# Hybrid decoder trunk: middle stage's tile outputs transposed by DMA instead of TensorE, and the seam's loads split in three

## What was changed

ScalarE issues one DMA transpose a tile, from `on` to a new SBUF buffer `onT` (two of them, each with its own semaphore); TensorE transposes only the keys, and `finish` reads `onT`. The last `finish(31)` moves behind the first late products of `pass_P`. The norm writes `on` with its heads in another order, as the one transpose of the whole tile wants it. In the last unit projection G2 moves from step 2 to step 3, and the attention's pairs 28 to 31 move forward on ScalarE and GpSimd. SyncE loads `hu_first` in three pieces: chunks 0 to 7 once pair 29 is done, chunks 12 to 15, and chunks 8 to 11 behind the last store of `ua`; the first gate product waits for the first piece alone.

```diff
@@ -774,7 +774,9 @@
-    return [w for w in WINDOWS[t] if u < 7 or w[0] != "M"] if u < 8 else []
+    if u == 7 and t > 1:
+        return [[("K", 1), ("G", 0), ("G", 1)], [("G", 2), ("G", 3)]][t - 2]
+    return WINDOWS[t] if u < 8 else []
@@ -805,27 +807,26 @@
     powg = sb(st_, "powg", [128, 2, 4], F32)
-    outs_turned = lambda n: ps[0 if n >= 26 else 7][:, 0:256].bitcast(BF16)
-    keys_turned = lambda n: ps[0 if n >= 28 else 7][:, 256:384].bitcast(BF16)
+    outs_turned = [sb(st_, "onT%d" % i, [128, 4, 128], BF16) for i in range(2)]
+    keys_turned = ps[7][:, 256:384].bitcast(BF16)
...
-    hu0_in = signal("G_hu0_in")
+    hu0_in, u0_in = signal("G_hu0_in"), signal("G_u0_in")
     p_in = [signal("G_p_in%d" % i) for i in range(4)]
...
     o_sq, o_sum, o_eps, o_rs, o_n = signal("G_o_sq"), signal("G_o_sum"), signal("G_o_eps"), signal("G_o_rs"), signal("G_o_n")
-    o_turn, ub_done = signal("G_o_turn"), signal("G_ub_done")
+    o_turn, ub_done = [signal("G_o_turn%d" % i) for i in range(2)], signal("G_ub_done")
     bank = {}
@@ -940,21 +941,10 @@
-        def turn_o(n):
-            tp = outs_turned(n)
-            for h in range(4):
-                ins = pe.transpose(out=tp[:, 128 * h:128 * h + 128], in_=on[n % 2][:, place(h), :], identity=ident[:])
-            ins.then_inc(*o_turn.mark(n))
-
-        def turns(n):
-
-            if n > 0:
-                pe.wait_ge(*o_n.at(n - 1))
-            hold(0 if n >= 27 else 7, *([k_tok.at(n + 1)] if n < 31 else []), *([ub_done.at(n - 1)] if n > 0 else []))
-            if n < 31:
-                turn_k(n + 1)
-            if n > 0:
-                turn_o(n - 1)
+        def turn_next(n):
+
+            hold(7, k_tok.at(n))
+            turn_k(n)
@@ -973,7 +963,7 @@
                 if n >= 0:
-                    turns(n - 1)
+                    turn_next(n)
                 for w in todo[1:-1]:
@@ -988,9 +978,6 @@
                     scores(0)
-        turns(31)
-        return turns
-
@@ -1020,6 +1007,9 @@
                 store(u - 2)
+            if u == 7:
+                sp.wait_ge(*ua_done.at(29))
+                sp.dma_start(out=hu_first[:, 0:8, :], in_=hu[0, :, 0:8, :]).then_inc(*hu0_in.mark(0, by=16))
             sp.wait_ge(*ua_done.at(4 * u + 3))
@@ -1027,10 +1017,10 @@
                 load(u + 2)
-        sp.dma_start(out=hu_first[:, 0:8, :], in_=hu[0, :, 0:8, :]).then_inc(*hu0_in.mark(0, by=16))
+        sp.wait_ge(*u_out[0].at(0))
+        sp.dma_start(out=hu_first[:, 12:16, :], in_=hu[0, :, 12:16, :]).then_inc(*u0_in.mark(0, by=16))
         sp.wait_ge(*ua_out.at(7))
-        sp.wait_ge(*u_out[0].at(0))
-        sp.dma_start(out=hu_first[:, 8:16, :], in_=hu[0, :, 8:16, :]).then_inc(*hu0_in.mark(1, by=16))
+        sp.dma_start(out=hu_first[:, 8:12, :], in_=hu[0, :, 8:12, :]).then_inc(*u0_in.mark(1, by=16))
         store(6)
@@ -1061,9 +1051,15 @@
             pool.tensor_tensor(out=st[c][:, 2, :], in0=st[c][:, 1, :], in1=powg[:, 1, :], op=ALU.pow).then_inc(*o_rs.mark(n))
-            if u < 7 and t < 2:
+            if u < 6 and t < 2:
                 pair(4 * (u + 1) + 2 * t)
                 pair(4 * (u + 1) + 2 * t + 1)
+            elif n == 24:
+                pair(28)
+                pair(29)
+                pair(30)
+            elif n == 25:
+                pair(31)
             if 2 <= n < 10:
@@ -1138,6 +1134,12 @@
+        def turn_o(n):
+            act.wait_ge(*o_n.at(n))
+            if n >= 2:
+                act.wait_ge(*ub_done.at(n - 2))
+            act.dma_start_transpose(out=outs_turned[n % 2][:], in_=on[n % 2][:].rearrange("p h d -> p (h d)")).then_inc(*o_turn[n % 2].mark(n, by=16))
+
@@ -1154,7 +1156,12 @@
                     last(act, *STORED)
-                if u < 8 and t in (1, 2):
+                if u == 7 and t == 0:
+                    pair(28)
+                    pair(29)
+                elif u == 7 and t == 1:
+                    pair(31)
+                elif u < 7 and t in (1, 2):
                     pair(4 * u + 2 * t - 1)
@@ -1162,6 +1169,8 @@
                     opening(act, 0, t, 0)
+                if n > 0:
+                    turn_o(n - 1)
                 if u:
@@ -1169,10 +1178,13 @@
                     after(u + (w[0] == "M"), w)
-                if u < 8 and t < 2:
+                if u < 7 and t < 2:
                     pair(4 * u + 2 * t)
+                if (u, t) == (7, 0):
+                    pair(30)
                 if u < 7 and t == 3:
                     act.activation(out=warm[:, 2 * u + 1:2 * u + 2], in_=gc[:, 0:1], func=AF.Exp)
+        turn_o(31)
@@ -1218,9 +1230,8 @@
             if n >= 2:
-                dve.wait_ge(*o_turn.at(n - 2))
                 dve.wait_ge(*s_ps.at(n - 2))
-            dve.tensor_copy(out=ktok[n % 2][:], in_=keys_turned(n)).then_inc(*k_tok.mark(n))
+            dve.tensor_copy(out=ktok[n % 2][:], in_=keys_turned).then_inc(*k_tok.mark(n))
@@ -1247,17 +1258,17 @@
             if n >= 2:
-                dve.wait_ge(*o_turn.at(n - 2))
-            dve.tensor_tensor(out=on[n % 2][:].rearrange("p (a h) d -> p a h d", a=2),
+                dve.wait_ge(*o_turn[n % 2].at(n - 2))
+            dve.tensor_tensor(out=on[n % 2][:].rearrange("p (h a) d -> p a h d", a=2),
                               in0=big[:, 5:7, 0:256].rearrange("p a (h d) -> p a h d", h=2),
...
             cols = slice(128 * t, 128 * t + 128)
-            dve.wait_ge(*o_turn.at(n))
+            dve.wait_ge(*o_turn[n % 2].at(n))
             dve.wait_ge(*gate.at(u, 3))
-            dve.scalar_tensor_tensor(out=sgg[u % 2][:, :, cols], in0=outs_turned(n).rearrange("p (h t) -> p h t", h=4),
+            dve.scalar_tensor_tensor(out=sgg[u % 2][:, :, cols], in0=outs_turned[n % 2][:],
                                      scalar=gc[:, 5:6], in1=sgg[u % 2][:, :, cols], op0=ALU.mult, op1=ALU.mult).then_inc(*ub_done.mark(n))
@@ -1300,7 +1311,7 @@
         finish(30)
-        finish(31)
+        return finish
     return tensor, sync, gpsimd, scalar, vector
@@ -1383,6 +1394,8 @@
             pe.wait_ge(*prod.at(0, m - 1 + w, 1 - w))
+        if (m, w) == (0, 0):
+            last(pe, "G_u0_in")
         if (m, w) == (0, 1):
@@ -1509,8 +1522,6 @@
             merge(0, m)
-            if m == EARLY:
-                turns(32)
         last(pe, "G_ub_done")
@@ -1720,7 +1731,7 @@
-    def vector(dve):
+    def vector(dve, finish):
         def products(g, m):
@@ -1766,6 +1777,8 @@
             products(0, m)
+            if m == EARLY:
+                finish(31)
         last(dve, "G_ub_done", "G_u_out0", "G_u_out1")
@@ -1812,7 +1825,8 @@
     mla[0](pe)
-    out_[0](pe, gla[0](pe, opening[0]))
+    gla[0](pe, opening[0])
+    out_[0](pe)
@@ -1835,8 +1849,7 @@
     mla[4](dve)
-    gla[4](dve, opening[3])
-    out_[4](dve)
+    out_[4](dve, gla[4](dve, opening[3]))
 c, ({n: sg_.values for n, sg_ in signals.items()}, {n: sg_.total for n, sg_ in signals.items()})
```

More of the change, by code:

```diff
@@ L822, in pass_G @@
                 grown, shrunk, last_e = signal("G_grown"), signal("G_shrunk"), signal("G_last_e")
-                kept_e = signal("G_kept_e")
                 q_out, k_out = signal("G_q_out"), signal("G_k_out")
@@ L910, in turn_k @@
                         u, t = n // 4, n % 4
-                        tp = keys_turned(n)
+                        tp = keys_turned
                         for p in range(2):
@@ L1199, in after @@
                                     dve.wait_ge(*zeroed.at("el", u % 2))
-                                dve.tensor_copy(out=el[u % 2][:, :, 0:1], in_=el[u % 2][:, :, 4:5]).then_inc(*kept_e.mark(u))
-                                dve.wait_ge(*kept_e.at(u))
+                                dve.tensor_copy(out=el[u % 2][:, :, 0:1], in_=el[u % 2][:, :, 4:5]).then_inc(*last_e.mark("kept", u))
+                                dve.wait_ge(*last_e.at("kept", u))
                                 dve.tensor_copy(out=el[u % 2][:, :, 1:5], in_=eb[:].rearrange("p a (t n) -> p a t n", n=128)[:, :, :, 127]).then_inc(*last_e.mark(u))
@@ L1444, in pg_bank, with tensor @@
                     return 4 if n == TAIL + 2 else 6
-                def tensor(pe, turns):
+                def tensor(pe):
                     rot = [0]
```

## The program it belongs to

```python
h = rmsnorm(x, norm_in_g)
cq, ckv, kr, gate_mla, gq, gk, gv, gk_low, gate_gla, merge_a, merge_b = split_in(h @ w_in)
...                                                # o_mla: causal attention
y_a = (o_mla * silu(gate_mla)) @ w_mla_br
log_a = log_sigmoid(gk_low @ w_gk_up + b_gk) / 16
o_gla = rmsnorm(gla_chunked(gq, gk, gv, log_a), gla_norm_g)   # 4 heads, 64 keys, 128 values
y_b = (o_gla * silu(gate_gla)) @ w_gla_br
merged = sigmoid(merge_a) * y_a + sigmoid(merge_b) * y_b
x = x + merged @ w_out
e = rmsnorm(p @ w_ple, ple_norm_g)
x = x + sigmoid(rmsnorm(x, ple_gate_norm_g) @ w_ple_gate) * e
return rmsnorm(x, final_norm_g)
```

## Baseline

| what | value |
|---|---|
| time, median of 3 runs | 1440.57 us (1440.34 to 1441.54) |
| profiled execution, its own time | 1440.8 us |
| span of its slowest core | 1439.1 us (cores 1431.2 to 1439.1) |
| TensorE busy | 1301.6 us (90%) |
| VectorE busy | 719.5 us (50%) |
| ScalarE busy | 771.0 us (54%) |
| mean granted TensorE clock, 8 cores | 0.977 to 0.983 |

### Profiler output for the unedited kernel

The page is one execution under the profiler, slowest core; times in us unless marked ns, Lnnn a source line. Parts: engine busy times, 40 slices in busy tenths (PEclk is TensorE's granted clock), DMA queues, the critical chain, the costliest instruction groups (busy, mean ns, idle before and its releaser), DMA issues.

```text
span 1439.1 us, 24459 instructions; the slowest of 8 cores (1431.2 to 1439.1 us)
## 1 busy us (share of the span) xinstructions
PE 1301.6 (90%) x6768; PEld 601.2 (42%) x6768; DVE 719.5 (50%) x950; ACT 771.0 (54%) x1167; POOL 458.6 (32%) x609
## 2 busy tenths in 40 slices
PE   3758889897899999999999699999999999999993
PEld 1324444444344444444444244444444444444441
DVE  4656454436444113655556344555555555555565
ACT  2547577776578986666666223333333333333343
POOL 2322122113203003455554233333333333333341
PEclk9989999999899999999999899999999999999997
DMA  8577558626324916678884526353534353534511
GB/s 206 156 185 163 148 113 181 154 89 158 84 83 113 160 61 161 132 159 204 175 184 104 115 85 184 77 137 75 133 80 137 77 139 81 140 81 81 126 47 61
DMA packets 123007, 180.84 MB, mean 126 GB/s; under 512 B 71663, under 2 KB 84352, under 8 KB 119680
## 3 DMA queue, kind: packets, MB, share of 16 engines
q1 hardware_dynamic: 103824, 138.32, 37.8%
q0 software_dynamic: 19056, 40.98, 14.5%
HBM read 124.15 MB, written 53.08 MB: 123 GB/s over the span
## 4 chain that ended last, share of the span: by engine, by line
PE 70%; issue 7%; ACT 7%; DVE 5%; DMA 4%; POOL 4%; SPq 1%; DVEq 0%; ACTq 0%; POOLq 0%
PE ps L1366 15%; PE ps L1506 8%; PE ps L418 7%; PE ps L1480 7%; PE ps L1373 7%; PE ps L437 7%; PE ps L329 5%; PE ps L876 3%; PE ps L893 3%; PE ps L1497 2%; ACT pT L647 2%; PE ps L375 1%; DMA hu<-hu 1%; DMA hTG<-x 1%; POOL hu L1042 1%
## 5 line engine op out<-in xcount | busy, mean ns | idle before, releaser
L647 ACT ACTIVATE pT<-ps 128x1024 bf16<-128x1024 f32 (+1 forms) x320 | 277.6, 894 | 114.7 <-PE ps L421 53.0
L418 PE MATMUL ps<-qT,kT 96*128 96x512 bf16 (+3 forms) x640 | 181.2, 352 | 18.7 <-ACT pT L647 11.5
L437 PE MATMUL ps<-pT,V 128*128 128x512 bf16 (+3 forms) x640 | 167.1, 350 | 2.9 <-DVE oc L739 2.8
L1366 PE MATMUL ps<-hu,wP 128*128 128x512 bf16 x512 | 122.5, 382 | 12.0 <-DMA hu<-hu 9.8
L1366 PE MATMUL ps<-wreg,wP 128*128 128x512 bf16 x512 | 120.9, 379 | 0.8 <-DVE t L1401 0.4
L1506 PE MATMUL ps<-wpg,x1nT 128*128 128x512 bf16 x512 | 117.4, 383 | 4.0 <-ACT x1nT L1677 4.0
L893 PE MATMUL ps<-hTG,wreg 128*128 128x512 bf16 x520 | 117.3, 379 | 1.4 <-ACT vs L1115 1.4
L1394 ACT ACTIVATE sa<-ps 128x512 bf16<-128x512 f32 x112 | 66.3, 592 | 96.2 <-DVE t L1401 52.1
L418 PEld LDWEIGHTS ps<-qT,kT 96*128 96x128 bf16 x640 | 62.7, 98 | 99.5 <-issue 60.1
L1609 POOL TENSOR_TENSOR stP<-stP,powc 128x1 f32<-128x1 f32 x64 | 32.8, 512 | 210.9 <-ACT junkP L1691 205.6
L1754 DVE TENSOR_TENSOR et<-et,sig 128x1024 f32<-128x1024 f32 x32 | 39.2, 1225 | 114.8 <-ACT sig L1684 114.7
(11 more groups left out here) (208 smaller groups left out, 2385.1 us busy)
## 6 DMA issues: line engine op xcount, KB each, us to landing
raw<-oc POOLq DMA_DIRECT2D x32, 512.0 KB, 4.5
xtP<-x SPq DMA_DIRECT2D x28, 512.0 KB, 5.3
out<-xtP SPq DMA_DIRECT2D x28, 512.0 KB, 4.0
xt<-x SPq DMA_DIRECT2D x26, 512.0 KB, 5.2
hTG<-hu SPq DMA_DIRECT2D x8, 1024.0 KB, 14.9
wreg<-hu SPq DMA_DIRECT2D x4, 2048.0 KB, 12.9
hu<-hu SPq DMA_DIRECT2D x3, 2048.0 KB, 13.3
hu<-hT SPq DMA_DIRECT2D x4, 1024.0 KB, 8.4
```

Source lines behind the costliest of these rows:

```text
L418: ins = pe.matmul(ps[o][:, c0:512], lhsT=kT[0:96, 2 * i + hh, T * 128:(T + 1) * 128], rhs=qT[b % 2][0:96, 2 * i + hh, c0:512], start=True, ...
L437: ins = pe.matmul(ps[o][:, c0:512], lhsT=V[:, T, i, hh:hh + 2, :].rearrange("p a d -> p (a d)"), rhs=pT[:, f % 4, hh, c0:512], start=j == ...
L647: act.activation(out=pT[:, f % 4, :, c0:512], in_=big[:, score_bank(f):score_bank(f) + 2, c0:512], func=AF.Exp, scale=SCALE).then_inc(*pro ...
L1366: ins = pe.matmul(ps[b][:], lhsT=wP[:, k, w * 1024 + m * 128:w * 1024 + (m + 1) * 128], rhs=hus[g % 2][:, k, :], start=k == 0, stop=k == 7)
```

## A guess before measuring

TensorE was taken to set the middle stage's pace, busy 38.97 us of 40. From 1440.6 us, minus 7 and 11.4, plus 0.5, 3 and 1.5, came 1427 us, range 1419 to 1441 us.

## Measured

The edit cost 2.1% of the run time.

The changed kernel takes 1474.35 us (median of 4 runs, against 1441.05 us for the kernel before); over the comparable runs the ratio is 1.0206, with a 95% interval of 1.0179 to 1.0233: 2.1% slower, about 30 us. The cores, which lay within 8 us of each other before, now spread from 1438.2 to 1477.8 us.

A forecast was written before the change was run, and what follows sets the result against it.

The forecast's parts named there:

- The transposes leave TensorE: Middle stage: four transposes per tile leave TensorE, 0.23 us a tile, about 7 us saved over 32 tiles.
- The wait for the landing: Middle stage: VectorE's gate product waits for each DMA transpose, 5 us slack; with ScalarE's issues 3 us of TensorE waits.
- The strongest rival: Middle stage: transposes land 8 us or more after issue, 25 tiles lose 1 us each, 1447 us; chance of slower 0.11.
- The seam: End of middle stage: 9.85 us load wait and slow first gate product go, 11.4 us saved; late quarter costs 0.5 us.
- ScalarE's issue: Middle stage: 1.22 us per transpose issue, ScalarE about 30.5 us of 40, sometimes late evictions; 3 us together with landing waits.
- the last tile: End of middle stage: its transpose lands later, last store and load behind it slip some 4 us, costing TensorE 1.5 us.

## Review

### Why the prediction was wrong

The forecast was 1427 us, range 1419 to 1441; the time was 1474.35 us.

**The transposes leave TensorE: held.** Taking them off was to save 0.23 us a tile, about 7 us. A tile's key and output transposes took 0.34 us of TensorE before the next projection began (711.18 to 711.52); now the key transposes alone take 0.11 us:

```profile
711.18 0.28 PE L913 MATMUL ps<-ident,kt 128*128 128x128 bf16 x2
```
```profile
756.86 0.28 PE L914 MATMUL ps<-ident,kt 128*128 128x128 bf16 x2
756.97 3.62 PE L894 MATMUL ps<-hTG,wreg 128*128 128x512 bf16 x16
```

**The wait for the landing: this step failed, and it is the main cause.** The prediction took landing from the last stage, 3.2 us and up to 5.0, gave VectorE 5 us of slack, and put 3 us of TensorE waits for this and ScalarE's issues together. The slack was sized about right: for the transpose issued at 770.86, VectorE stood ready for the product 6.2 us after the issue. The landing wasn't. In the middle stage its median was 4.6 us, but one transpose a unit was issued into SyncE's burst of 3.5 MB (a store of 0.5 MB and 3 MB of loads) and landed after up to 16.8 us. VectorE waited 47.5 us in all on the slowest core, and TensorE 35.4 us behind it. With all transposes issued but only the last two waited for, the time went from 2.1% above the kernel before to 0.37% above (1445.8 us); with the burst's attention rows cut to an eighth, and every wait kept, to 0.09% below (1439.1 us). These two runs show it from both sides.

**The strongest rival was this mechanism with the wrong shape.** The prediction named as the strongest way to the other side that every transpose lands 8 us or more after its issue and a tile loses 1 us, for 1447 us. In fact most tiles lose nothing, and five of core 5's 32 lose up to 9.0 us of TensorE each. A median landing and a mean DMA share of 0.87 hide that: SyncE's loads go out at one point of each unit, and the transpose that ScalarE issues in step 3, behind the next unit's gate projections, meets them.

**The clock was left out.** After a TensorE wait of 9.02 us the granted clock was 0.50, and the products behind the long waits are slow: the query, key and gate projections (line 894) average 404 ns (512 of them) where they averaged 379, which is 12.8 us more, and the value projections (line 892) 388 ns (210 of them), 1.9 us more. This balances core 5's middle stage, 36.0 us longer: 35.4 of waits for the state update, 14.7 of slower products, 5.8 of small new waits for ScalarE, less 6.4 for 28 tiles' transposes, 9.85 for the seam's wait and 1.7 for a projection that is no longer computed twice: 37.9 us, 1.9 more than measured.

**The seam: right in kind, over-sized.** The wait for the last load of activations (9.85 us) and the slow first product behind it were to go, 11.4 us, and 0.5 us to come for the one quarter of them that still loads late. With the seam's part alone, the transposes left on TensorE, the kernel took 0.9968 of the time before, 4.6 us less. The 9.85 us did vanish, and the first product took 1.89 us in place of 3.46. In their place stood 4.11 us for the late quarter (core 1), slow products behind it, 1.10 us for a bank and 2.60 us for ScalarE, whose two attention pairs now come before an exponential that TensorE's banks wait for. The late quarter's load is issued at 800.42 in that run, and the last one was at 798.11 before on the same core: it still stands behind the last store of `ua`, and the early loads don't bring that store forward (793.80, before 792.96). In the changed kernel itself the wait for the late quarter was 1.0 us on core 5 and between 0 and 3.0 us on the 8 cores.

**ScalarE's issue and the last tile.** The issue was sized rightly, 1.22 us expected and 1.26 us measured. That ScalarE isn't the bottleneck held as well: between 660 and 700 us it was busy 21.74 us of 40, with four issues beside. But being late with an eviction costs more than was put down: in the run with the lighter burst TensorE waited 6.8 to 12.1 us for ScalarE, by core, between 560 and 830 us, against 3.9 us with the seam's part alone and 0.2 to 1.3 us before. So even without the late landings the time would have been far from the forecast of 1427 us; it was 1439.1 us with the lighter burst. What issues and traffic cost without the waits is bounded, not separated: the kernel with unread transposes took 10 us more than the one with the seam's part alone, that with the lighter burst 3 us more, and some 7 us of TensorE time saved must be added to each. The first of the two has waits for landings of its own on ScalarE, the second 1.4 to 6.9 us of VectorE's. The last store was to slip 4 us and cost 1.5; no slip was visible: from the first gate product to the end core 5 took 2.3 us less than before.

**Why a transpose of 128 KB takes 16.8 us is only partly settled.** Plain loads issued at that time landed as late, on GpSimd's queue (`POOLq`) and on SyncE's, where they also stand behind one another. Some of them between 763 and 790 us, KB each and median us to landing:

```profile
wml<-w_mla POOLq DMA_DIRECT2D x2, 512.0 KB, 14.9
hTG<-hu SPq DMA_DIRECT2D x1, 1024.0 KB, 20.1
...
wglb<-raw SPq DMA_DIRECT2D x4, 128.0 KB, 17.6
```

The DMA queues of after between 763 and 790 us (packets, MB, share of 16 engines):

```profile
q1 hardware_dynamic: 1348, 2.63, 47.6%
q0 software_dynamic: 816, 1.57, 41.7%
q10 hardware_dynamic: 854, 0.21, 5.0%
```

A packet took 0.153 us on SyncE's queue, 0.221 us on GpSimd's and 0.025 us on ScalarE's (share x 16 engines x 27 us / packets). If each of the transpose's 34 packets an engine takes a turn with one of either, 13.6 us come out, and 16.0 us with the 2.4 us of an undisturbed landing, where 16.8 us was measured. The Trainium skill has such a rule in "DMA: Bandwidth & Descriptors", section "Queues, rings and completion order": each DMA engine goes round-robin over its queue rows, packet by packet. By that rule, and if the packets that the trace counts are those that take turns, a transpose of one head of four, with 10 packets an engine, would land after an estimated 6 us. It landed after 10.0 to 11.4 us at most on the 8 cores, and the kernel took 1.0065 of the time before. So three quarters of the size account for some 6 us of the 16.8. A straight line through the two sizes, an estimate, leaves some 8 us at no packets; about 2 of them an undisturbed landing takes as well (2.2 to 2.4 us), and the other 6 are the burst's in a way that no run here separates.

### What to carry to other kernels

- Before work moves from a compute engine to a DMA, look at what else is issued at that moment of the loop, not at the mean share or at a median landing elsewhere; the longest landing counts, once per period.
- If the reader of that DMA runs in order ahead of work on the critical path, its slack must exceed the longest landing. Moving the reader within the step only moved the wait, from the state update to the masked scores.
- A load issued earlier frees only as much as the last piece allows: follow the latest piece back to the store that it stands behind.

### What was unexpected of the hardware

- The same DMA transpose landed in 2.4 us at best and in 16.8 us beside a burst of 3.5 MB (17.3 us on another core), 24.3 us at worst in the run with unread transposes. It was alone on ScalarE's queue, and that gave no protection.
- The changed kernel's cores differ by 39.6 us in one execution (1438.2 to 1477.8) though they run the same program; TensorE's waits for the state update go with it, 9.5 us on the fastest core and 35.4 us on the slowest. Other executions had other cores at the end, so it isn't a slow core.
- The kernel before computed the last unit's projection G3 twice (520 products of that line against 512 after), for 1.7 us that cost nothing, since they lay ahead of the seam's 9.85 us of waiting for a DMA.
